# Hybrid decoder step with a product-key expert layer: other places for TensorE's six pieces among the four weighted sums of a step

### What does this kernel compute?

```python
h   = rmsnorm(x, norm_mix_g) * (1 + sc1) + sh1
q, k, v, bg, cg, hc = split(h @ w_in)
x   = x + g1 * (concat([attention(q, k, v), bg * short_conv(cg * hc)]) @ w_out)
h2  = rmsnorm(x, norm_ffn_g) * (1 + sc2) + sh2
# peer_ffn: 8 heads, 16 of 16384 experts for each token and head
q   = (h2 @ wq);  sc = q . keys                       # scores of 2 x 128 keys
s_top, i_top = top_k(sc, 16)                          # then top 16 of the 256 sums
experts, gates = ..., softmax(best)
act = gelu(einsum('thkd,td->thk', u_tab[experts], h2))
y   = einsum('thk,thkd->td', gates * act, v_tab[experts])
x   = x + g2 * y
```

### Which lines change?

TensorE's order in a step was: piece 0, sum 0, pieces 1 and 2, sum 1, piece 3, sum 2, piece 4, sum 3, piece 5. It is now: piece 0, sum 0, pieces 1 and 2, sum 1, pieces 3 and 4, sum 2, piece 5, sum 3. The programs of the other engines are the same.

```diff
                 if 1 <= n <= UNITS:
                     weigh(n - 1, 1)
-                if i + 3 < last_i:
-                    piece(i + 3)
+                for q in (3, 4):
+                    if i + q < last_i:
+                        piece(i + q)
                 if 1 <= n <= UNITS:
                     weigh(n - 1, 2)
-                if i + 4 < last_i:
-                    piece(i + 4)
+                if i + 5 < last_i:
+                    piece(i + 5)
                 if FIRST <= n + 2 < UNITS:
                     scores(n + 2)
                 if 1 <= n <= UNITS:
                     weigh(n - 1, 3)
-                if i + 5 < last_i:
-                    piece(i + 5)
```

### What did one profiled run look like?

The page is one execution under the profiler, slowest core; times in us unless marked ns, Lnnn a source line. Parts: engine busy times, 40 slices in busy tenths (PEclk is TensorE's granted clock), DMA queues, the critical chain, the costliest instruction groups (busy, mean ns, idle before and its releaser), DMA issues.

```text
span 3335.0 us, 31561 instructions
## 1 busy us (share of the span) xinstructions
PE 1843.4 (55%) x9992; PEld 854.7 (26%) x9992; DVE 2031.7 (61%) x5099; ACT 710.7 (21%) x1975; POOL 2059.1 (62%) x2219
## 2 busy tenths in 40 slices
PE   3888676878366763255444444444444444445434
PEld 1355464444122320023121211211111121112100
DVE  3242645557687676565666666666666766676663
ACT  2012222222232232112221222122122222121112
POOL 2131465666567457566777777777777777767774
PEclk7988788889677975677666667667767666665666
DMA  7632999999999999999999999999999999999997
GB/s 275 221 124 79 342 410 353 409 376 392 384 377 379 354 352 410 406 394 365 410 409 409 409 410 404 409 403 408 405 402 409 401 404 409 403 405 407 405 403 263
DMA packets 395372, 1233.03 MB, mean 370 GB/s; under 512 B 54855, under 2 KB 106035, under 8 KB 391862
## 3 DMA queue, kind: packets, MB, share of 16 engines
q0 software_dynamic: 305984, 1110.19, 84.5%
q1 hardware_dynamic: 44042, 72.50, 6.2%
q10 hardware_dynamic: 45180, 48.33, 4.3%
HBM read 1215.76 MB, written 16.12 MB: 369 GB/s over the span
## 4 chain that ended last, share of the span: by engine, by line
DMA 27%; POOL 26%; PE 17%; DVE 14%; issue 11%; ACT 2%; DVEq 2%; ACTq 1%; SPq 0%; POOLq 0%
DMA arena<-in_peer_u,eid 13%; POOL arena L480 13%; POOL arena L491 13%; DMA arena<-in_peer_v,eid 11%; DVE arena L1473 8%; PE PS L775 4%; PE PS L657 4%; PE PS L624 2%; PE PS L636 2%; PE PS L607 1%; DMA arena<-in_w_ada 1%; DMA arena<-in_peer_wq 1%; PE PS L668 1%; ACTq L896 1%; DVE arena L1462 1%
## 5 line engine op out<-in xcount | busy, mean ns | idle before, releaser
L1473 DVE CUSTOM_DVE_ANT_0 arena<-arena,PS 128x1024 f32<-128x1024 f32 x1056 | 1243.3, 1215 | 483.5 <-DMA arena<-in_peer_u,eid 321.3
L775 PE MATMUL PS<-arena 128*32 128x512 f32 x4224 | 831.9, 928 | 1202.5 <-DMA arena<-in_peer_v,eid 1064.2
L480 POOL DMA_INDIRECT arena<-in_peer_u,eid x1056 | 994.4, 942 | 526.7 <-issue 282.9
L491 POOL DMA_INDIRECT arena<-in_peer_v,eid x1056 | 1000.3, 947 | 469.5 <-issue 299.0
L775 PEld LDWEIGHTS PS<-arena 128*32 128x32 f32 x4224 | 162.8, 145 | 1669.5 <-issue 1452.0
L1484 DVE SCALAR_TENSOR_TENSOR wgt<-gex,grec,gel 128x16 f32<-128x16 f32 x66 | 15.6, 236 | 408.4 <-ACT gel L1099 407.7
L1104 ACT ACTIVATE arena<-sel,wgt 128x32 f32<-128x32 f32 x1056 | 231.0, 307 | 40.7 <-DVE wgt L1484 40.7
L624 PE MATMUL PS<-arena 128*128 128x256 f32 (+1 forms) x576 | 176.2, 462 | 23.4 <-DVE arena L1319 21.4
L752 PEld LDWEIGHTS PS<-arena 128*128 128x128 f32 x1280 | 150.8, 197 | 46.1 <-issue 41.5
L752 PE MATMUL PS<-arena 128*128 128x128 f32 x1280 | 158.4, 283 | 3.3 <-ACT arena L1089 3.3
L1094 ACT ACTIVATE arena<-PS 128x256 f32<-128x256 f32 x42 | 16.1, 384 | 669.6 <-PE PS L763 669.6
(11 more groups left out here) (232 smaller groups left out, 2014.5 us busy)
## 6 DMA issues: line engine op xcount, KB each, us to landing
arena<-in_w_ada SPq DMA_DIRECT2D x24, 1024.0 KB, 8.1
arena<-in_peer_u,eid POOLq DMA_INDIRECT x1056, 9.7
arena<-in_peer_v,eid POOLq DMA_INDIRECT x1056
arena<-in_peer_wq ACTq DMA_DIRECT2D x13, 1024.0 KB, 10.2
arena<-in_peer_wq SPq DMA_DIRECT2D x4, 2048.0 KB, 41.6
arena<-in_w_in SPq DMA_DIRECT2D x14, 512.0 KB, 7.9
arena<-in_w_in ACTq DMA_DIRECT2D x14, 512.0 KB, 15.3
arena<-in_x_prompt ACTq DMA_DIRECT2D x13, 512.0 KB, 14.9
```

What stands on the lines that cost most here:

```text
L480: po.indirect_dma_start(out=Ur[:, k % RING, :], out_offset=None, in_=a["peer_u"], in_offset=bass.IndirectOffsetOnAxis(ap=eid[m % 4][:, k:k ...
L491: po.indirect_dma_start(out=Vr[:, k % RING, :], out_offset=None, in_=a["peer_v"], in_offset=bass.IndirectOffsetOnAxis(ap=eid[m % 4][:, k:k ...
L775: last = mm(PS[j * GT:(j + 1) * GT, half, :], dsel[m % 2][:, k, :], Vr[:, k % RING, half * 512:(half + 1) * 512], start=m % 2 == 0 and q = ...
L1473: last = ve.tensor_tensor_reduce(out=Ur[:, k % RING, :], in0=Ur[:, k % RING, :], in1=hP, scale=1.0, scalar=0.0, op0=ALU.mult, op1=ALU.add, ...
```

### How long did it take before?

| what | value |
|---|---|
| time, median of 3 runs | 3331.31 us (3330.17 to 3340.89) |
| the profiled execution | 3336.95 us, span 3335.0 us, TensorE clock 0.73 |
| PE / DVE / ACT / POOL busy | 55% / 61% / 21% / 62% |
| DMA, mean over the span | 370 GB/s, 1233.03 MB |
| chain that ended last, by engine | DMA 27%, POOL 26%, PE 17%, DVE 14%, issue 11% |

### Did it help?

Change in run time: -0.47%.

| what | before | after |
|---|---|---|
| time, median of 9 runs | 3333.35 us (3330.17 to 3340.89) | 3318.57 us (3315.46 to 3325.99) |
| ratio, 95% interval | | 0.9953 (0.9944 to 0.9962) |
| the profiled execution, its span | 3336.95 us, 3335.0 us | 3317.61 us, 3315.8 us |

The kernel became faster by 0.47%, about 15 us. The page after has the same 31561 instructions, and TensorE's busy time is 2.2 us less (1841.2 against 1843.4 us). Its chain that ended last has less of the V rows' transfers (6% of the span against 11%) and more of the U rows' (16% against 13%).

The account below looks back on a forecast made before the run. Transfers of the gathered table rows were taken to bound the 17 steps with pieces; two or three steps gaining 4.5 us each, about 9 us off 3331, gave 3322 us, range 3306 to 3341.

Parts of the forecast that it names:

- this piece holds the gelu and the next first sum: Step near 700 us: ScalarE copies out the sixth piece before the gelu; moving it shortens the next-first-sum chain about 4.5 us.
- two or three of 17 steps: Steps still carrying pieces, about 550 to 1260 us: two or three gain the whole 4.5 us, about 9 us off 3331.
- at most some 25 us of idle transfer time: Steps with pieces: idle transfer time about 19 us, perhaps 25 with short holes; a new TensorE order returns that at most.
- the third sum, one piece later: Steps with pieces: the third sum comes 4 to 5 us later, which twelve gathers already in flight should cover.
- The way to the other side: Sixth piece's bank waits, 4 to 8 us, delay fourth sum and V gathers: nearer 3345 us; slower by over 0.3%: 0.19.
- nothing moves from about 1300 us on: Behind the steps that carry pieces, from about 1300 us on: no change in time.

### Why was the prediction right?

**The main cause of the measured gain is that the sixth piece of a step no longer stands ahead of ScalarE's next gelu.** Before, this piece followed TensorE's fourth sum. ScalarE copies it out, or issues the weight load behind it, ahead of the next gelu, so the gelu waited for it, VectorE for the gelu, the U buffers for VectorE, and the gathers for the buffers. With this piece alone moved ahead of the fourth sum, the kernel took 0.9968 of the time before (0.9957 to 0.9979), with the full change 0.9953 (0.9944 to 0.9962): two thirds of the gain. With TensorE's order untouched and only ScalarE's handling of the sixth piece put behind the gelu, it took 0.9973 (0.9962 to 0.9984), and 0.9971 (0.9960 to 0.9982) when this was done for the projection pieces only. That deferral and the change together gave 0.9965 (0.9951 to 0.9978), no more than the change alone, so they remove largely the same wait. They do so in the four steps of input projection, from 614 to 811 us of the kernel before: these took 197.0 us before, 189.4 with the change, 184.0 with the deferral and 185.3 with both.

The Trainium skill, in PSUM — Partial Sum Buffer, section "Engine vs sequencer instructions", says that ScalarE's queue is strictly first in, first out. The trace agrees: the gelu, whose input was ready by 687 us, ran at 700.5 us, behind a load issued at 696.7 us for the sixth piece and two copies.

**This does not cover the whole gain.** The eight steps from 811 to 1218 us became 10.9 us shorter, while the wait for the gelu fell there only from 53.4 to 48.4 us, the sixth piece alone brought 1.4 us and the deferral 0.4. With the fifth piece alone moved they were 7.6 us shorter. That gain was largely lost again ahead of 614 us, so that this kernel as a whole took 0.9993. The late gain belongs mostly to the fifth piece, and its cause was not isolated.

- **That this piece holds the gelu and the next first sum, by about 4.5 us in the step at 700 us:** right, with two corrections. The wait for the gelu went from 13.79 to 9.53 us, and the next first sum started 4.7 us earlier. But the piece did not slip wholly into a wait: the fourth sum came 2.8 us later (691.32 against 688.57), the next piece began 3.3 us earlier, and the other 1.5 us are that this piece ran shorter (6.97 against 8.45 us). And ScalarE does not copy this sixth piece out, as was said; VectorE does, and ScalarE only issues a weight load that waits for it. What ends the gelu's wait there now is the copy of the sums, which needs the fourth sum.
- **That two or three of 17 steps would bring 4.5 us each, 9 us in all:** this is the step that was mis-sized. Measured are 15 us. The stretch had 14 such steps, not 17 (three more lie ahead of it). Counted from first sum to first sum, eleven of them got shorter, by 0.2 to 4.5 us each, and three longer by up to 0.8 us: only one step brought the whole 4.5 us, and many brought a part. That the sum came as near as it did is in part luck, as too few steps were counted and the fifth piece was given no gain at all. The reason for counting few steps was that the share of DMA was 1.02 there. That share hid room: in the input-projection steps the kernel before moved 395 GB/s at a share of 1.02, the one after 410 GB/s at 1.04.
- **That at most some 25 us of idle transfer time could be had:** the gain of 15 us lies under it, but the bound itself was too low. The steps from 560 to 1256 us move 264 MB (379 GB/s for 696 us); at the 410 GB/s of full windows that would be about 643 us, by this estimate 53 us less.
- **That the third sum, one piece later, is covered by the gathers in flight:** in the main right, and at its limit. GpSimd's waits for the sums rose from 65.4 to 87.5 us, while its waits for the dots fell from 69.0 to 23.5. With the sixth piece ahead of the third sum as well they reached 139.6 us and the kernel was 0.24% slower than before.
- **The way to the other side, that the sixth piece waits for the fifth's bank of PSUM, and passes that on to the fourth sum:** the wait is there, but small: 2.76 us in the step at 685 us, where the fourth sum still waited 2.34 us for its rows afterwards.
- **That nothing moves from about 1300 us on:** right, within 2 us. From the end of the pieces to the end of the span are 2078.7 us before (from 1256.3) and 2076.9 us after (from 1238.9).

A higher granted clock is at most a small part of the gain. TensorE was busy for 480.7 us in the 14 steps before and 477.7 us after, 3.0 us less, at a mean clock of 0.82 in both. In the four steps of input projection the clock was 0.92 against 0.89, and TensorE was busy 2.4 us less.

The prediction gave the fifth piece's move a possible cost and no gain. Moved alone it gave 0.9993 (0.9983 to 1.0004), no difference that can be told from none, and on top of the sixth piece 0.9953 in the place of 0.9968, where the intervals still touch. Its single trace shows 6 us lost in the steps up to 614 us and 8 us gained behind 811 us. A part of the late gain is visible in VectorE's waits for the output projection (line L1275, L1274 after), which hold its own dot products; timeline of VectorE, before and then after the full change:

```profile
1109.65 1.23 DVE L1275 TENSOR_TENSOR PS<-PS,arena 128x1024 f32<-128x1024 f32 x1 [2.33 <-PE PS L636]
...
1141.39 1.23 DVE L1275 TENSOR_TENSOR PS<-PS,arena 128x1024 f32<-128x1024 f32 x1 [15.58 <-PE PS L636]
...
1194.45 1.23 DVE L1275 TENSOR_TENSOR PS<-PS,arena 128x1024 f32<-128x1024 f32 x1 [8.12 <-PE PS L636]
```

```profile
1097.35 1.23 DVE L1274 TENSOR_TENSOR PS<-PS,arena 128x1024 f32<-128x1024 f32 x1 [2.87 <-PE PS L636]
...
1126.66 1.23 DVE L1274 TENSOR_TENSOR PS<-PS,arena 128x1024 f32<-128x1024 f32 x1 [13.15 <-PE PS L636]
...
1176.76 1.23 DVE L1274 TENSOR_TENSOR PS<-PS,arena 128x1024 f32<-128x1024 f32 x1 [5.34 <-PE PS L636]
```

That is 26.0 against 21.4 us: 4.7 us of the 10.9 at most. In the same stretch this wait is 27.6 us in all before, 22.9 us with the fifth piece alone moved and 27.0 us with the sixth alone, which fits the fifth piece. Where the rest of the late gain comes from stays open, and that this wait is a cause of it was argued from traces, not isolated.

### What carries over to other kernels?

When work is woven between the links of a loop, ask for each piece which engine takes its result and what stands behind that in the engine's own program: a piece that ends late holds everything its consumer was to do next, here the gelu of the next unit. Put the piece into a wait of the producer that exists anyway (here the wait for the last rows), or put its consumer behind the urgent work; doing both brings little more. One more piece ahead of a sum that frees buffers cost nothing that could be measured here (0.9993), a second one cost more than the whole gain (1.0024).

### What did the runs show of the hardware?

The share of busy DMA engines did not show lost transfer rate here. In the kernel before, two neighbouring windows had a full share and a low rate (window, length, engines, clock, share, GB/s):

```profile
866.00:880.00 14.00, 6.66 (x24) 3.11 (x24) 7.30 (x14) 2.35 (x10) 9.90 (x11) 0.57 1.03 309
880.00:895.00 15.00, 0.00 (x0) 0.00 (x0) 4.79 (x10) 2.46 (x11) 2.28 (x3) 0.50 1.02 353
```

From 1600 to 3000 us, where the gathers run steadily, the kernel moves 405 to 410 GB/s at a share of 1.02 to 1.03. The low windows differ from these: three loads of `w_out`, issued from 862.8 to 864.2 us, ran beside the gathers. Between 866 and 895 us the queue of these loads (q10) took as much of the engines' time as the gathers' queue, 54% against 47%. The Trainium skill, in Perfetto Trace Analysis, section "Identifying the Most-Contended Engine", advises to judge the DMA by HBM utilization in the place of occupancy, which it calls misleading for 16 engines. This case agrees: the rate rose from 379 to 390 GB/s over the steps with pieces, while the share went only from 0.99 to 1.00.
